# Encoder block on eight cores: 28 gate units of two blocks placed between the parts of the state-space (S5) output product, with other rates, chunk order and load pieces

**Trace summary.** How to read it: one execution, slowest core, us unless ns; L and a number is a source line. 1 busy time by engine, 2 the same in 40 slices (tenths; PEclk the granted TensorE clock), 3 DMA queues, 4 the chain that set the end, 5 groups by cost and what they waited for, 6 DMA issues and landing times.

```text
span 2107.4 us, 50519 instructions; the slowest of 8 cores (2096.3 to 2107.4 us)
## 1 busy us (share of the span) xinstructions
PE 1946.7 (92%) x17458; PEld 1063.8 (50%) x17458; DVE 1040.4 (49%) x1873; ACT 1498.4 (71%) x1930; POOL 383.8 (18%) x478
## 2 busy tenths in 40 slices
PE   6899989898869999989999999999999999999997
PEld 1445544444435555555555555555555555444443
DVE  5476777767736665666312332232224223564564
ACT  2445545466559999999999999999999997322231
POOL 2243342433213233222100010000000100101111
PEclk9999999999979999999999999999999999999999
DMA  9957767546576888865522242424424532311321
GB/s 253 214 157 190 206 198 245 172 131 195 127 219 175 210 205 192 217 183 146 148 76 88 73 137 74 131 78 137 132 75 125 158 95 75 130 61 60 121 80 40
DMA packets 157971, 301.92 MB, mean 143 GB/s; under 512 B 24744, under 2 KB 90696, under 8 KB 154504
## 3 DMA queue, kind: packets, MB, share of 16 engines
q0 software_dynamic: 52512, 156.43, 26.8%
q1 hardware_dynamic: 104352, 140.12, 23.5%
q10 hardware_dynamic: 864, 2.15, 0.4%
HBM read 227.12 MB, written 85.20 MB: 148 GB/s over the span
## 4 chain that ended last, share of the span: by engine, by line
PE 57%; ACT 5%; issue 3%; DMA 3%; DVE 2%; POOL 0%; SPq 0%; DVEq 0%; ACTq 0%; POOLq 0%
PE a_S L1513 20%; PE a_O L1536 10%; PE z_pf L1636 9%; ACT a_pT L1697 4%; PE z_pf L1622 3%; PE z_pf L1607 3%; DMA a_V<-V_d 3%; PE a_S L1636 2%; PE a_S L1607 2%; PE a_S L1622 1%; PE a_O L1636 1%; PE z_pf L1566 1%; PE a_O L1607 1%; PE a_O L1622 1%; DVE z_x L1830 1%
## 5 line engine op out<-in xcount | busy, mean ns | idle before, releaser
L1697 ACT ACTIVATE a_pT<-a_S 128x1024 bf16<-128x1024 f32 x1056 | 1046.3, 1026 | 64.3 <-PE a_O L1536 25.8
L1513 PE MATMUL a_S<-a_Q,a_K 70*128 70x512 bf16 (+3 forms) x2304 | 644.2, 364 | 51.6 <-ACT a_pT L1697 23.9
L1536 PEld LDWEIGHTS a_O<-a_V,a_pT 128*128 128x128 bf16 x8448 | 395.8, 98 | 223.4 <-issue 8.8
L1536 PE MATMUL a_O<-a_V,a_pT 128*128 128x65 bf16 x8448 | 433.4, 194 | 0.0
L1513 PEld LDWEIGHTS a_S<-a_Q,a_K 70*128 70x128 bf16 x2304 | 196.9, 98 | 272.2 <-issue 138.6
L1802 DVE SCALAR_TENSOR_TENSOR z_t<-z_th,z_pf 128x512 f32<-128x512 bf16 x77 | 52.8, 686 | 206.6 <-PE z_pf L1622 204.5
L660 PE MATMUL p_pf<-p_hT,wu 128*128 128x512 bf16 x512 | 123.6, 397 | 29.7 <-DVE p_Q L819 16.9
L483 POOL TENSOR_SCALAR p_hn<-p_x,p_rstd 128x1024 bf16<-128x1024 f32 x32 | 102.8, 3213 | 197.3 <-DVE p_rstd L835 196.9
L634 PE MATMUL p_pf<-wv,p_hT 128*128 128x512 bf16 x512 | 122.2, 382 | 4.6 <-DVE p_V L818 2.4
L1441 POOL TENSOR_SCALAR z_rstd<-z_ss 128x4 f32<-128x4 f32 (+1 forms) x11 | 2.1, 189 | 645.2 <-ACT z_junk L1669 350.4
L660 PE MATMUL p_pf<-p_hT,wk 128*128 128x512 bf16 x512 | 119.1, 384 | 0.0
(11 more groups left out here) (333 smaller groups left out, 2903.6 us busy)
## 6 DMA issues: line engine op xcount, KB each, us to landing
a_K<-K_d SPq DMA_DIRECT2D x288, 140.0 KB
a_V<-V_d SPq DMA_DIRECT2D x288, 130.0 KB
p_x<-x POOLq DMA_DIRECT2D x56, 512.0 KB, 7.0
z_x<-x POOLq DMA_DIRECT2D x32, 512.0 KB, 7.6
out<-z_x POOLq DMA_DIRECT2D x32, 512.0 KB, 4.6
M_d<-s_M SPq DMA_DIRECT2D x32, 320.0 KB, 4.3
z_mg<-M_d POOLq DMA_DIRECT2D x32, 320.0 KB, 4.3
V_d<-p_V POOLq DMA_DIRECT2D x16, 520.0 KB, 8.5
```

What stands on the lines that cost most here:

```text
L1513: mm = pe.matmul(S[a % 2][:, c0:c0 + nq * 128], lhsT=k_t[:, k0:k0 + 128], rhs=q_t[:, i0 * 128:(i0 + nq) * 128], start=(j == 0), stop=(not ...
L1536: mm = pe.matmul(o3[:, i0 + t, :], lhsT=pT[a % 3][:, c0:c0 + 128], rhs=v_t[:, kt - 8 * c, :], start=new, stop=ends)
L1697: act.activation(out=pT[a % 3][:], in_=S[a % 2][:], func=AF.Exp).then_inc(s_exp, 1)
```

**Old kernel.**

| what | before |
|---|---|
| median of 3 runs | 2115.9 us (2115.18 to 2124.4) |
| the profiled execution's own time | 2108.57 us |
| its span on the slowest core | 2107.4 us |
| PE busy | 1946.7 us (92%) |
| ACT busy | 1498.4 us (71%) |
| DVE busy | 1040.4 us (49%) |
| exponentials, 128x1024 | 1056, 1046.3 us, 1026 ns each |
| bytes moved by DMA | 301.92 MB |

**Computes.**

```python
h = rmsnorm(x, g_norm) * (1.0 + scale) + shift
q, k, v, f_logit, z_a, u, z_b, g_a, g_b = split(h @ w_in)
y_a = forgetting_attention(q, k, v, log_f)           # causal softmax, 8 heads of 64
y_a = y_a * silu(z_a)
y_b = gelu(s5_ssm(u, ...))                           # 32 groups of 16 channels, 64 complex states
y_b = y_b * sigmoid(y_b @ w_glu + b_glu)
y_b = y_b * silu(z_b)
merged = sigmoid(g_a) * (y_a @ w_up_a) + sigmoid(g_b) * (y_b @ w_up_b)
x = x + gate * (merged @ w_out)
return rmsnorm(x, g_final)                           # SEQ 8192, D_MODEL 1024
```

**Modification.** It works inside the second stage, in `plan()` and in the programs of the engines. Y of a group is split into Ya (3 matmuls that need no scan) and Y (4 that do). From group 4 on, one ga or gb unit of block 0 or block 1 stands between Ya and Y: 28 units in all, 16 of block 0 and 12 of block 1. Their tanh goes to SBUF homes (the tile of w_out, not loaded yet, and a new tile gx), and h of the second block to the tile of w_up_a for that time. The rate in S5 rises from 0.22 to 0.36, a unit costing 0.11 a matmul in S5 and 0.22 in a gate; with the gate units a group takes 9.3 slots. Weights are loaded in pieces of half their rows of k, w_up_a and w_out later than before. The chunks of queries are taken in the order 5, 6, 4, 3, 2, 7, 1, 0 in place of 7 down to 0. From block 1 on glu and zb stand ahead of za, and block 0's glu starts no sooner than 26 slots behind the last Y. The transposed attention output is stored and reloaded from ScalarE's queue. The diff, cut to its core:

```diff
-RATE_5, RATE_B = 0.22, 0.42
+YB_LAG = 26
+GS = (5, 6, 4, 3, 2, 7, 1, 0)
+NPRE = 28
+X_LAG = 4
+RATE_5, RATE_B = 0.36, 0.42
...
-        g = NCH - 1 - o
+        g = GS[o]
...
     order = []
+    pre = [("ga" if i // 4 % 2 == 0 else "gb", b, 4 * (i // 8) + i % 4) for b in range(2) for i in range(16)][:NPRE]
+    W.pre = {key: i for i, key in enumerate(pre)}
     for g in range(32):
-        order += [("S", g), ("W", g), ("Y", g)]
+        order += [("S", g), ("W", g), ("Ya", g)]
+        if 4 <= g < 4 + NPRE:
+            order.append(pre[g - 4])
+        order.append(("Y", g))
     for b in range(NCH + 1):
-        if b < NCH:
+        if b == 0:
             order += [("za", b, fc) for fc in range(4)]
-        if b >= 1:
-            order += [("o", b - 1, t, fh) for t in range(4) for fh in range(2)]
         if b < NCH:
             for fc in range(4):
                 order += [("glu", b, fc), ("zb", b, fc)]
+        last = [("o", b - 1, t, fh) for t in range(4) for fh in range(2)]
+        if b == 1:
+            order += [("za", b, fc) for fc in range(4)] + last
+        elif b >= 1:
+            order += last
+        if 2 <= b < NCH:
+            order += [("za", b, fc) for fc in range(4)]
+        if b < NCH:
             for fc in range(9):
                 if fc < 8:
-                    order += [("ga", b, fc), ("gb", b, fc)]
+                    order += [k for k in (("ga", b, fc), ("gb", b, fc)) if k not in W.pre]
                 if fc > 0:
                     order += [("ua", b, fc - 1), ("ub", b, fc - 1)]
-    size = {"S": (4, 0.11), "W": (4, 0.11), "Y": (7, 0.11), "T": (8, 0.06), "glu": (4, 0.22), "ua": (4, 0.22), "ub": (4, 0.22)}
+    size = {"S": (4, 0.11), "W": (4, 0.11), "Ya": (3, 0.11), "Y": (4, 0.11), "T": (8, 0.06), "glu": (4, 0.22), "ua": (4, 0.22), "ub": (4, 0.22)}
...
-        return (RATE_5 if kind in ("S", "W", "Y") else RATE_B) if s <= W.NSLOT else 0.95
-
...
-        bank = n % 2 if not late else min(range(8), key=lambda i: (due[on_bank[i]] if on_bank[i] else -1, i))
-        n += 1
-        ready = slot
-        if on_bank[bank] is not None:
+        bank = min(range(8 if late else 2), key=lambda i: (due[on_bank[i]] if on_bank[i] else -1, i))
+        if kind == "Y":
+            bank = W.bank["Ya", key[1]]
+            ready = max(slot, due["x", key[1]] + X_LAG)
+        else:
+            ready = slot
+        if kind != "Y" and on_bank[bank] is not None:
             ready = max(ready, due[on_bank[bank]])
             W.before[key] = on_bank[bank]
         if kind == "za" and key[2] == 0:
-            ready = max(ready, W.end["T", key[1], 1] + 12)
+            ready = max(ready, W.end["T", key[1], 1] + 18)
         elif kind == "glu" and key[2] == 0:
-            ready = max(ready, W.end["za", key[1], 3] + 1)
+            ready = max(ready, (W.end["Y", 31] + YB_LAG) if key[1] == 0 else slot)
         elif kind == "ua" and key[2] == 0:
-            ready = max(ready, due["zbe", key[1]])
+            ready = max(ready, due["yab", key[1]])
         elif kind == "o" and key[2:] == (0, 0):
             ready = max(ready, due["mg", key[1]])
         if ready > slot:
             slot, credit = ready, 0.0
         count, cost = size.get(kind, (8, 0.22))
         for i in range(count):
-            if kind == "Y" and i == 3 and due["x", key[1]] + 3 > slot:
-
-                slot, credit = due["x", key[1]] + 3, 0.0
...
-                due["x", key[1]] = e + 2
-                dve.append((e + 2, 2, ("x", key[1])))
+                due["x", key[1]] = e + 1
+                dve.append((e + 1, 2, ("x", key[1])))
+        elif kind == "Ya":
+            due[key] = 10 ** 6
         elif kind == "Y":
             due[key] = e + 1
-            dve.append((e + 1, 2, ("arg", key[1])))
-            act.append((e + 4, 0, ("s5", key[1])))
-            dve.append((e + 7, 0, ("yo", key[1])))
+            dve.append((e + 1, 0, ("ev", key[1])))
+            dve.append((e + 3, 3, ("arg", key[1])))
+            act.append((e + 9, 0, ("s5", key[1])))
+            dve.append((e + 11, 3, ("yo", key[1])))
...
+        gx = sb("z_gx", [128, max(NPRE - 16, 1), 512], BF16)
+        h_next = wua[:].rearrange("p k n -> p (k n)").rearrange("p (k n) -> p k n", k=8)
+        wo_g = wo[:].rearrange("p k n -> p (k n)").rearrange("p (k n) -> p k n", k=16)
...
-                half, part = (slice(0, 512), slice(512, 1024)), (i - 6) % 2
-                if i == 2:
-                    pool.dma_start(out=hTb[0][:], in_=K.hT_d[NCH - 1]).then_inc(s_h[0], 16)
-                elif i == 3:
-                    weight(wza[:], K.w_in[:, C_ZA:C_ZA + 512], s_wz)
-                elif i == 4:
-                    weight(wzb[:], K.w_in[:, C_ZB:C_ZB + 512], s_wz)
-                elif i == 5:
+                def part(sem, dst, src, n):
+                    k = slice(4 * n, 4 * n + 4)
+                    pool.dma_start(out=dst[:, k, :], in_=src.rearrange("(kc p) n -> p kc n", p=128)[:, k, :]).then_inc(sem, 16)
+
+                def gate_in(wt, col, q, n, sem):
+                    part(sem, wt[:, :, 512 * q:512 * q + 512], K.w_in[:, col + 512 * q:col + 512 * q + 512], n)
+
+                if i in (0, 1):
+                    pool.dma_start(out=hTb[0][:, 4 * i:4 * i + 4, :], in_=K.hT_d[GS[0]][:, 4 * i:4 * i + 4, :]).then_inc(s_h[0], 16)
+                elif i in (2, 3):
+                    gate_in(wga, C_GA, 0, i - 2, s_wga)
+                elif i in (4, 5):
+                    gate_in(wgb, C_GB, 0, i - 4, s_wgb)
+                elif i in (7, 8):
+                    gate_in(wga, C_GA, 1, i - 7, s_wga)
+                elif i in (10, 11):
+                    gate_in(wgb, C_GB, 1, i - 10, s_wgb)
+                elif i in (13, 14):
+                    pool.dma_start(out=h_next[:, 4 * (i - 13):4 * (i - 13) + 4, :], in_=K.hT_d[NCH - 2][:, 4 * (i - 13):4 * (i - 13) + 4, :]).then_inc(s_hn, 16)
+                elif i in (16, 17):
+                    part(s_wz, wza, K.w_in[:, C_ZA:C_ZA + 512], i - 16)
+                elif i in (19, 20):
+                    part(s_wz, wzb, K.w_in[:, C_ZB:C_ZB + 512], i - 19)
+                elif i == 22:
                     weight(wgl[:], K.w_glu, s_wz)
-                elif i in (6, 7):
-                    weight(wga[:, :, half[part]], K.w_in[:, C_GA + 512 * part:C_GA + 512 * part + 512], s_wg)
-                elif i in (8, 9):
-                    weight(wgb[:, :, half[part]], K.w_in[:, C_GB + 512 * part:C_GB + 512 * part + 512], s_wg)
-                elif i == 10:
-                    weight(wua[:], K.w_up_a, s_wu)
-                elif i == 11:
+                elif i == 25:
                     weight(wub[:], K.w_up_b, s_wu)
-                elif i == 12:
-                    pool.dma_start(out=wo[:], in_=K.wo_d).then_inc(s_wo, 16)
...
+            late_in(0)
+            late_in(1)
             pool.dma_start(out=gfin[:], in_=K.gfin_rep).then_inc(s_gf, 16)
-            for g in range(2, 34):
+            for g in range(2, 35):
                 if g < 32:
                     s5_in(g)
-                if g % 2 == 0:
-                    late_in(g // 2)
-                if g == 32:
-
-                    pool.wait_ge(s_yst, 16)
-                    pool.dma_start(out=yaT[:], in_=K.yaT_d[0]).then_inc(s_ya, 16)
-                pool.wait_ge(s_dve, dn["yo", g - 2])
-                pool.dma_start(out=K.y_d[:, (g - 2) * 16:(g - 1) * 16, :], in_=yo[g % 2]).then_inc(s_y5[g % 2], 16)
+                    late_in(g)
+                if g == 33:
+
+                    if NPRE > 16:
+                        pool.wait_ge(s_pf, max(pf[k] for k in W.pre))
+                    weight(wua[:], K.w_up_a, s_wu)
+                if g >= 3:
+                    pool.wait_ge(s_dve, dn["yo", g - 3])
+                    pool.dma_start(out=K.y_d[:, (g - 3) * 16:(g - 2) * 16, :], in_=yo[(g - 3) % 2]).then_inc(s_y5[(g - 3) % 2], 16)
...
+                        h_ = hTb[b % 2]
+                        if key in W.pre:
+                            if b == 1:
+                                h_ = h_next
+                            if fc % 4 == 0:
+                                if b == 0:
+                                    pe.wait_ge(s_h[0], 32)
+                                else:
+                                    pe.wait_ge(s_hn, 32)
+                                pe.wait_ge(s_wga if kind == "ga" else s_wgb, 32 * (fc // 4 + 1))
+                        elif kind == "ga" and fc == 0:
+                            pe.wait_ge(s_wga, 64)
+                            pe.wait_ge(s_wgb, 64)
...
+                if key in W.pre:
+                    return act.activation(out=gate_home(key), in_=p, func=AF.Tanh, scale=0.5)
+                act.wait_ge(s_dve, d1["ub", b, fc - 2] if fc >= 2 else dn[th_second, b, 3])
                 return act.activation(out=thb[2 * (fc % 2) + (0 if kind == "ga" else 1)][:], in_=p, func=AF.Tanh, scale=0.5)
...
+            def turned_out(o):
```

(100 more changed lines are left out.)

18 lines of the change are left out of this document (6 added, 12 removed).

**Effect.** The edit cost 1.2% of the run time.

The changed kernel is slower: the ratio to the kernel before is 1.0121, with a 95% interval of 1.0092 to 1.015. Its undisturbed executions took 2138.51 and 2143.36 us. (Two of its four executions had one die at a lower clock, so the plain median of 2195.49 us says nothing; the ratio leaves them out.) The profiled execution took 2143.36 us, with a span of 2142.3 us on core 2. PE was busy 1929.9 us, ACT 1504.8 us and DVE 1047.3 us: nearly the same work as before, in a longer span.

A forecast was written before the change was run, and what follows sets the result against it. ScalarE was taken to pace S5 slots and TensorE those behind. Dense work moved from behind the attention saves 73 us, against 25 and 4 us of longer attention: about 44 us off, 2074 us, range 2050 to 2104.

The forecast's parts named there:

- What bounds S5: S5 slots: ScalarE's exponentials pace them at 1.036 us a slot, and the scores wait mostly on the exponential.
- some 0.2 us a slot to spare: TensorE in S5: 0.69 us of attention in a slot leaves this spare time, which the busy share hides.
- What a gate unit costs in S5: S5 slots: with a tanh every 9.3 slots and less slack, from 1.036 to about 1.12 us, +25 us over 298 slots.
- a little is lost to new waits between Ya, gate and Y: S5 groups: waits around the inserted gate unit were expected to cost a little, with no figure given.
- The dense work moved: Behind the attention: 330 fewer dense matmuls, 224 made in S5 and 106 in slots won, 73 us off.
- The blocks behind S5: Slots behind S5: 1.111 us each, paced by TensorE; 56 more such slots in place of 1.036 add 4 us.
- the new order to cost nothing: Chunk order: moves no work, each block's attention still ready before it is asked for; taken as nothing.
- The rival that was named: S5: group loads come late on DMA engines at 0.84; slots 1.30 us, 54 us more, end near 2126; slower given 0.05.

**Why the prediction was wrong.**

The prediction was 2074 us, faster; the measured ratio is 1.0121, slower. **The main cause is that the 28 gate units lengthened the S5 slots of the attention by about 51 us.** With them taken out of S5, slots 40 to 320 took 304 us in place of 355 (the kernel before: 296), and the kernel was at 1.0022 of the time before. A second cause is a burst of stores and loads at each block's end, 20 us. (A slot lasts from the start of one of the 1056 exponentials to the start of the next; times of slots are medians of the eight cores.)

- **What bounds S5.** The prediction read that ScalarE paces the S5 slots, and that TensorE has some 0.2 us a slot to spare behind its busy share of 0.91. The spare time is there: in the kernel with VectorE's GELU work dealt out later and the block loads held back, six of eight matmuls of every gate unit were left out, and slots 40 to 320 took 333 us in place of 335. The matmuls fit in the spare time.
- **What a gate unit costs in S5, the step that failed.** The prediction said that S5 slots go "from 1.036 to about 1.12 us (an estimate)", 25 us in all, and that "a little is lost to new waits between Ya, gate and Y". They went to 1.27 us, some 45 us more than the estimate over its 298 slots, and those waits were not little: one of them alone, behind VectorE's GELU work, made 20 us. The estimate compared sums of busy time per engine, and asked for each whether the sum fits. But a unit also has three meetings with other engines, and every one stands in an in-order stream. First, its first matmul waits for a PSUM bank that VectorE frees. In the changed kernel VectorE had GELU work of the group before ahead of that, and with this work dealt out two slots later, slots 40 to 320 took 335 us in place of 355. Second, its tanh goes between two exponentials: a slot with a gate's tanh alone lasts 1.38 us, where an undisturbed one lasts 0.90 to 0.99, so some 0.46 x 28 = 13 us, an estimate from the slots. Where it meets a GELU tanh (17 of the 28), the slot takes 1.92 us, and with the GELU tanh alone 1.42. Third, the unit holds its bank until the tanh is done, and TensorE's next product of S5 waits for it: 11 us of idle TensorE in slots 40 to 320, with the GELU work late or not. Some 29 us of the units' 51 are left without the late GELU and without the matmuls; that they are the second and third meeting, and how they split, was not tested by itself.
- **The dense work moved.** The prediction had 330 dense matmuls fewer behind the attention, 73 us. The time behind the attention fell by 64 us (322 to 258). The size missed a little: an S5 group takes 10.0 slots on average and not 9.3, S5 ended at slot 319, and the plan makes 268 more dense matmuls in the attention, not 330.
- **The blocks behind S5.** The prediction held the slots there at 1.111 us, and the new order to cost nothing. Most slots kept their length, but slots 400 to 1055 took 771 us in place of 741. Two waits that had spread GpSimd's requests were gone. With glu and zb ahead of za, the wait for zb is over before the output stores of the last block go out, so y_b no longer comes behind it. And x no longer stands behind the reload of the transposed attention output, which the change moved to ScalarE's queue; in the kernel before, x was asked for 27 to 109 us behind the stores. So stores and loads of 5.5 MB (2 of out, 1 of h, 0.5 of y_b, 2 of x) are asked for in 12 us, and the scores wait up to 4.7 us for V on the profiled core. With y_b and x held back to the fourth unit of the second up-projection, slots 400 to 1055 took 751 us. Which of the two lost waits matters more was not tested. The other 10 us are mostly the last block's loads, still close to loads of V near the end of the attention, and a wait of 2.2 us for VectorE in slot 495.
- **The rival that was named.** It had the S5 slots at 1.30 us and an end at 2126 us. The length was nearly right (1.27), but its reason, loads for a group that come late on full DMA engines, was not: the DMA share in S5 fell from 0.84 to 0.69, and without the gate units, and with the groups no less frequent, slots 40 to 280 were back at 261 us (306 with them, 255 before). That VectorE's and ScalarE's queues could bring the same length of slot was not thought of.

The sum of the attention: 51 us by the gate units, 8 by the rest of the change in slots 40 to 320, 6 in slots 320 to 400, and 30 behind, 20 of them by the burst, are 95 against 94 measured. Less 64 behind the attention, that is some 30 us, or 1.4% of the span; the ratio says 1.2%. With the GELU work later and the loads apart, the ratio was 0.9977: the idea pays, and by about a tenth of what was forecast.

A page's rule bears on the second cause. The Trainium skill, in "DMA: Bandwidth & Descriptors", section "Issuing engines are not separate DMA queues", says that DMAs started by different engines run on the same 16 DMA engines and interleave. The trace agrees: K and V come from SyncE's queue and the burst from GpSimd's, and the scores waited 3.48 us for V while the DMA engines' busy share was 0.82 over 27 us.

**What to carry to other kernels.**

Spare time on an engine, read from sums over a stage, is a bound on what could be gained and not the price of filling it. In this loop of in-order streams with two buffers, sums that fit still left both engines idle. So count for each unit moved its meetings (the bank it waits for, what stands ahead of the release, the eviction between two paced instructions, who needs the bank next), and look for the slot where they fall. When the order of blocks is changed, or a transfer moves to another queue, read every transfer's wait again: a wait that was also spacing two bursts may be over before they begin, or gone. Leaving out the matmuls but keeping the schedule is a cheap way to tell an engine's work from its waits.

**What the runs showed of the hardware.**

Exponentials of 128x1024 have records of 1026 ns, yet where ScalarE is never idle between them they start most often 0.90, 0.92 or 0.99 us apart; records of neighbours overlap, so the mean duration is not the pace of a full ScalarE. The Trainium skill, in "ScalarE: Activation LUTs", section "What ACT_TABLE_LOAD costs", says that back-to-back ACTIVATEs overlap by about 93 ns, and 1026 - 93 = 933 ns, an estimate from that figure, lies within these.

Six matmuls of 512 columns take 6 x 0.22 = 1.3 us behind the attention. In S5, leaving six out of every gate unit gave 2 us in all, 2 / 28 = 0.07 us a unit; the cores differ by 5 us, so the factor between the two stages is large and not exact. After a stall of TensorE the slots that followed were longer too. Behind that at slot 800 (5.9 us on the median core) the next two took 2.1 us each, and the granted clock of the profiled core fell to the lower of its two levels (1.2 GHz) for 6.8 us. On core 3, where slot 800 took 2.33 us, the clock did not fall and the next two slots took 1.11 us. So a long stall cost more than its own length.
